# State product behind the scores, the square of x later, and one-element gelu and silu activations ahead of their blocks, in an eight-core decoder layer

## The chip, the cores and the metric

The kernel runs on the 8 cores of one Trainium2 chip. Each core takes one prompt of 2048 tokens and 16 sampling sequences of 8 tokens; the cores don't talk to each other. The metric is the device time of the slowest core in microseconds. Three runs of the kernel before gave 460.05, 461.99 and 462.23 us, median 461.99.

## What is computed

One layer of a decoder in which two groups of heads work side by side on one projection of the normalised input:

```python
h = rms_norm(x, norm_pre);  z = h @ w_in                 # 1024 -> 3584 columns: su sv sg q k v rg
su, sv = gelu(z_su), gelu(z_sv)                          # A: spatial gating in chunks of 128
a_out = silu(z_sg) * (su * (tril(W_s) @ layer_norm(sv) + b_s))
q, k = rotary(z_q), rotary(z_k) * dk**-0.5               # B: retention, 4 heads of 128
o = (scores(q, k) * decay) @ v + (q * w_q) @ S;  S = gamma**128 * S + k.T @ (v * w_kv)
b_out = silu(z_rg) * group_norm(o)
mix = concat(a_out, b_out) @ w_out
x = x + rms_norm(mix, norm_post)
x = x + sigmoid(x @ w_ple_gate) * (p @ w_ple_proj)
```

The outputs are x of prompt and samples, the states S, and the normalised sv rows of the samples.

## The kernel before

Each core works on 17 tiles of 128 rows: 16 chunks of its prompt, and one tile with all its sample rows, which stands at position 8. All weights lie in SBUF as bf16. The first four tiles go through the projections together while the weights arrive; position 4 comes next, and from position 5 to 15 a loop runs, one position p after another, with a written-out order for every engine. Position 16 (LAST) has its own code. The engines meet only through semaphores, and each engine works off its own list in order.

In the loop three tiles are in flight: p is projected, u = p - 1 gets its output projection, w = p - 2 its gate and the last residual. Position p reads so on each engine:

- TensorE: z(q), gate(w), sgu(u), ple(w), z(k), mixtr(u) (transposes, L621 and L623), z(v), out_half(u, 0), qktr(p) (transposes, L537 and L539), state(p) (L554), out_half(u, 1), scores(p), z(sv), o(p), z(su), z(rg), z(sg), x1tr(u) (transposes, L644). z(...) is L529: 8 matmuls of 512 columns into one of two PSUM banks, which is why z(q) waits for rga of the position before, z(rg) for sva and z(sg) for sua. Ahead of state stands a wait for yg(w), which frees banks G[2] and G[3]. At positions 9 to 14 up to three state_sample groups (L604) update sample states; the first of them waits for vm, masked copies that VectorE makes.
- ScalarE: th(w) (tanh), mixTa(u), vb(p), qkTa(p) (L995, copies the transposes of q and k out of PSUM), sbf (L1000, bf16 copy of S), sq2(u) (L1010, square of the mix with its sum), sva (L956, gelu), sua (L963, gelu), sq(p + 1) (L939, square of the next tile's x with its sum), rga (L976, silu), sga (silu), x1Ta(u). Ahead of an activation that needs another table a table load is put automatically, and it runs when the waits of that activation are met.
- VectorE: rab(q), bias, mixa(u), yg(w), rab(k), y(w), S(p) (L1270), sc(p) (L1257), gn(p) (L1279), x1(u) (ends with the cast of L1323), ln(p), ot(p), vx(p).
- GpSimd: susg(u) (L1606), mixb(u), rot(q), xTc(p + 1), pT(p + 1) (L1633), rot(k) (L1575), vh(p) (L1584), rstd2(u), grs(p), lnrs(p), norm(p + 1) (L1562 to L1568, four small operations that turn the sum of sq into the row scales). At p = 6 and 7 it also issues eight transfers of sample states each (L1637): three ahead of rot(k), three behind vh, two behind norm.
- SyncE issues the loads of x, its transpose, p and the rotary table for p + 1, and the store of y(p - 2).

vb, sva and the other evictions of position p read the row scales that norm(p) wrote. o(p) reads the bf16 state that sbf wrote at the prompt tile before.

Of the kernel before, what the change touches and what calls it, by code (L numbers as in the profile page):

```python
# [9 lines left out]
AF = mybir.ActivationFunctionType  # L10
# [4 lines left out]
NCH = 16  # L15
# [46 lines left out]
for _i, (_n, _c, _s, _e) in enumerate(PIECES):  # L62
# [11 lines left out]
        "xtA sq vb qkTa sva sua rga sga sbf mixTa sq2 x1Ta th castA "  # L74
# [57 lines left out]
def build_program():  # L132
# [29 lines left out]
    with stack:  # L162
# [294 lines left out]
        def tensor_program(e):  # L457
# [355 lines left out]
            for p in range(5, LAST):  # L813
# [22 lines left out]
                e.wait_ge(sem["yg"], w + 1)  # L836
                if not T[p].sample:
                    state(p)
                if len(ups) > 2:
                    state_sample(ups[2])  # L840
                out_half(u, G[1], 1)
                scores(p, G[2])
                z(p, "sv")
# [70 lines left out]
        def scalar_program(e):  # L914
# [82 lines left out]
            def sbf(t):  # L997

                e.wait_ge(sem["S"], t + 1)
                e.activation(out=Sbf[(t + 1) % 2][:], in_=Sst[:], func=AF.Copy).then_inc(sem["sbf"], 1)  # L1000

            def mixTa(p):
                e.wait_ge(sem["mixtr"], p + 1)
                e.activation(out=T[p].A, in_=PTv, func=AF.Copy).then_inc(sem["mixTa"], 1)  # L1004
# [118 lines left out]
            for p in range(5, LAST):  # L1123
                u, w = p - 1, p - 2
                th(w, PAIR_A)
                mixTa(u)
                vb(p, zb(p, "v"))
                qkTa(p)
                if not T[p].sample and T[p].t < NCH - 1:
                    sbf(T[p].t)  # L1130
                sq2(u, PAIR_A)
                sva(p, zb(p, "sv"))
                sua(p, zb(p, "su"))
                sq(p + 1)
                rga(p, zb(p, "rg"))
                sga(p, zb(p, "sg"))
                x1Ta(u)
            p, u, w = LAST, LAST - 1, LAST - 2
# [35 lines left out]
        def vector_program(e):  # L1174
# [298 lines left out]
            for p in range(5, LAST):  # L1473
# [14 lines left out]
                if not T[p].sample:  # L1488
                    S(p)
                else:  # L1490
                    qm()
                if len(ups) > 2:
                    usd(ups[2])
                sc(p, G[2])
                if T[p].sample:
                    x1(u, PAIR_A)
                    ln(p)
                    vx(p)
                    gn(p, G[4])
                else:  # L1500
                    gn(p, G[4])
                    x1(u, PAIR_A)
                    ln(p)
                    ot(p, G[4])
                    vx(p)
# [51 lines left out]
        def gpsimd_program(e):  # L1557
# [140 lines left out]
            for p in range(5, LAST):  # L1698
# [4 lines left out]
                rot(p, "q")  # L1703
                xTc(p + 1)
# [19 lines left out]
                norm(p + 1)  # L1724
# [10 lines left out]
            rot(p, "q")  # L1735
            rot(p, "k")
# [104 lines left out]
```

## Time and profile before

| | before |
|---|---|
| median of 3 runs | 461.99 us |
| the profiled execution | 461.9 us |
| its span (slowest of 8 cores, 453.7 to 460.0) | 460.0 us |
| TensorE busy (matmuls) | 409.9 us, 89% |
| VectorE busy | 312.4 us, 68% |
| ScalarE busy | 235.8 us, 51% |
| GpSimd busy | 227.0 us, 49% |
| loop, positions 5 to 15 | 134.91 to 414.77 |
| position 16 and the end | 45.23 us |

The span counts from the first to the last instruction of one core; the execution's own time is 1.9 us above it. Position p begins where TensorE starts z(q): 134.91 (p = 5), 162.30, 185.62, 215.74, 245.28, 271.71, 295.90, 319.90 (p = 12), 343.91, 367.92, 391.45 (p = 15), 414.77 (p = 16). A busy share is an average over stages; a gap is read from the stretch in which it lies.

### The profile page before, as it was taken

What the parts mean: (1) busy time and instruction counts of PE and PEld (TensorE: products, weight loads), DVE (VectorE), ACT (ScalarE), POOL (GpSimd) and SP (SyncE); (2) the same over time, 40 slices, a digit from 0 to 9 for tenths busy, and PEclk for the clock granted to TensorE, in tenths of its full rate; (3) what the DMA queues carried; (4) which work ended last, traced back from release to release, by engine and by line L of the source; (5) the groups of instructions that cost most, each with busy time, mean ns of one, the idle gap of its engine ahead of it and who ended that gap; (6) DMA issues with size and microseconds to landing.
All of it is one profiled execution on the core that took longest, in us unless ns stands there. A gap on an engine that the chain in (4) does not pass through costs nothing.

```text
span 460.0 us, 8583 instructions; the slowest of 8 cores (453.7 to 460.0 us)
## 1 busy us (share of the span) xinstructions
PE 409.9 (89%) x2528; PEld 204.1 (44%) x2528; DVE 312.4 (68%) x662; ACT 235.8 (51%) x311; POOL 227.0 (49%) x316
## 2 busy tenths in 40 slices
PE   4797986998797999869699899999999999999984
PEld 4333443454443454334355445454544544445532
DVE  2496899657774475537456877777778686757656
ACT  4446975684423646327154363737282737363542
POOL 0753366736504285583735455463727272736530
PEclk9999999899999899989999999999999999999998
DMA  8999989975047309356215763536260705010202
GB/s 220 319 310 319 327 246 289 286 239 161 19 143 217 110 2 219 33 121 109 24 48 175 206 179 96 174 112 188 87 207 1 228 2 184 1 48 0 70 0 92
DMA packets 48940, 66.83 MB, mean 145 GB/s; under 512 B 11136, under 2 KB 32640, under 8 KB 48896
## 3 DMA queue, kind: packets, MB, share of 16 engines
q1 hardware_dynamic: 40448, 64.20, 45.1%
q0 software_dynamic: 8448, 2.10, 5.2%
q8 instruction: 21, 0.34, 0.3%
q14 instruction: 23, 0.19, 0.1%
HBM read 54.75 MB, written 13.63 MB: 149 GB/s over the span
## 4 chain that ended last, share of the span: by engine, by line
PE 45%; DMA 20%; DVE 12%; POOL 10%; issue 8%; SPq 2%; ACT 1%; POOLq 0%; DVEq 0%; ACTq 0%
PE ps_z L529 22%; DMA s_stage<-w_in 8%; PE ps_g L637 7%; PE ps_g L658 5%; DMA s_pst<-pT 3%; DMA s_ba<-w_in 2%; DMA yp<-s_x 2%; DMA s_xst<-w_gate 2%; DMA s_xst<-w_ple 1%; DVE s_ba L1318 1%; DVE s_stat L1279 1%; DVE s_tmp L1296 1%; DMA s_su<-st 1%; PE ps_z L503 1%; PE ps_g L670 1%
## 5 line engine op out<-in xcount | busy, mean ns | idle before, releaser
L529 PE MATMUL ps_z<-s_win,s_xt 128*128 128x512 bf16 x672 | 158.5, 382 | 1.2 <-ACT s_ba L1020 0.5
L529 PEld LDWEIGHTS ps_z<-s_win,s_xt 128*128 128x128 bf16 x672 | 62.7, 98 | 74.7 <-issue 9.4
L637 PE MATMUL ps_g<-s_wout,s_xt 128*128 128x512 bf16 x240 | 57.6, 387 | 1.3 <-DVE s_ba L1318 1.3
L658 PE MATMUL ps_g<-s_wgate,s_xt 128*128 128x512 bf16 x224 | 50.6, 379 | 2.4 <-DVE s_ba L1318 2.4
L1020 ACT ACTIVATE s_ba<-ps_g 128x1024 f32<-128x1024 f32 x14 | 14.3, 1024 | 53.8 <-PE ps_g L658 50.9
L503 PE MATMUL ps_z<-s_win,s_xt 128*128 128x512 bf16 x128 | 31.7, 394 | 4.8 <-ACT s_tmp L956 1.9
L637 PEld LDWEIGHTS ps_g<-s_wout,s_xt 128*128 128x128 bf16 x240 | 22.7, 99 | 28.1 <-issue 3.7
L658 PEld LDWEIGHTS ps_g<-s_wgate,s_xt 128*128 128x128 bf16 x224 | 21.9, 98 | 28.4 <-issue 2.5
L1004 ACT ACTIVATE s_xt<-ps_t 128x1024 bf16<-128x1024 bf16 x16 | 16.4, 1024 | 34.9 <-PE ps_t L623 34.9
L1575 POOL TENSOR_TENSOR s_kr<-s_tmp 128x512 bf16<-128x512 f32 x15 | 21.4, 1423 | 20.2 <-DVE s_tmp L1220 20.1
L1590 POOL TENSOR_SCALAR s_stat<-s_stat 128x1 f32<-128x1 f32 x17 | 4.5, 263 | 52.9 <-DVE s_stat L1228 52.9
L1270 DVE SCALAR_TENSOR_TENSOR s_Sst<-s_Sst,ps_g 128x128 f32<-128x128 f32 x60 | 13.2, 282 | 24.4 <-PE ps_g L554 24.4
L995 ACT ACTIVATE s_qk<-ps_t 128x1024 bf16<-128x1024 bf16 x15 | 15.3, 1021 | 26.2 <-PE ps_t L539 26.2
L1305 DVE TENSOR_TENSOR ps_g<-ps_g,s_cf 128x512 f32<-128x512 f32 x17 | 11.8, 697 | 22.2 <-PE ps_g L613 22.2
L1617 POOL TENSOR_SCALAR s_stat<-s_stat 128x1 f32<-128x1 f32 x15 | 4.7, 315 | 42.3 <-ACT s_xt L1010 37.0
L1279 DVE BATCH_NORM_STATS2 s_stat<-ps_g 128x6 f32<-128x128 f32 x64 | 14.2, 284 | 15.6 <-PE ps_g L568 15.6
L1296 DVE TENSOR_SCALAR s_tmp<-ps_g,s_stat 128x128 f32<-128x128 f32 x64 | 21.9, 404 | 4.2 <-POOL s_stat L1600 3.6
L1318 DVE SCALAR_TENSOR_TENSOR s_ba<-ps_g,s_stat,s_gpost 128x1024 f32<-128x1024 f32 x15 | 18.9, 1263 | 5.4 <-POOL s_stat L1619 5.4
L1333 DVE TENSOR_TENSOR s_x<-s_x,s_ba 128x1024 f32<-128x1024 f32 x15 | 22.1, 1473 | 0.4
L956 ACT ACT_TABLE_LOAD x13 | 16.7, 1283 | 10.4 <-PE ps_z L529 10.4
L1606 POOL TENSOR_TENSOR s_su<-s_su,s_tmp 128x512 f32<-128x512 f32 x17 | 21.5, 1268 | 0.5 <-ACT s_tmp L991 0.5
L1612 POOL TENSOR_TENSOR s_kr<-s_tmp 128x512 bf16<-128x512 f32 x16 | 20.8, 1299 | 1.1 <-ACT s_tmp L976 0.7
(218 smaller groups left out, 840.0 us busy)
## 6 DMA issues: line engine op xcount, KB each, us to landing
s_stage<-w_in SPq DMA_DIRECT2D x17, 512.0 KB, 11.3
s_x<-x SPq DMA_DIRECT2D x16, 512.0 KB, 5.9
yp<-s_x SPq DMA_DIRECT2D x14, 512.0 KB, 3.0
s_xst<-xT SPq DMA_DIRECT2D x13, 512.0 KB, 5.4
s_ba<-w_in SPq DMA_DIRECT2D x7, 512.0 KB, 11.4
s_ba<-w_out SPq DMA_DIRECT2D x6, 512.0 KB, 5.5
s_stage<-st SPq DMA_DIRECT2D x10, 256.0 KB, 4.2
ss_out<-s_stage SPq DMA_DIRECT2D x10, 256.0 KB, 5.8
```

The source lines that it names most:

```text
L503: m = e.matmul(out=bank, lhsT=T[p].A[:, k, :], rhs=win[:, k, nb * 512:(nb + 1) * 512], start=(k == 0), stop=(k == 7))
L529: m = e.matmul(out=Z[n % 2], lhsT=T[p].A[:, k, :], rhs=win[:, k, nb * 512:(nb + 1) * 512], start=(k == 0), stop=(k == 7))
L637: m = e.matmul(out=bank, lhsT=c.A[:, k, :], rhs=wout[:, k, n * 512:(n + 1) * 512], start=(k == 0), stop=(k == 7))
L658: m = e.matmul(out=pair[:, n * 512:(n + 1) * 512], lhsT=c.A[:, k, :], rhs=wgate[:, k, n * 512:(n + 1) * 512], start=(k == 0), stop=(k == 7))
L956: e.activation(out=c.sv, in_=bank, func=AF.Gelu_apprx_tanh, scale=c.rstd).then_inc(sem["sva"], 1)
L1279: m = e.bn_stats(out=c.gst[h], in_=o4[:, h, :])
L1296: m = e.tensor_scalar(out=c.ot[:, h * 128:(h + 1) * 128], in0=o4[:, h, :], scalar1=c.gmv[h][:, 0:1], scalar2=c.grs[:, h:h + 1], op0=ALU.su ...
L1318: e.scalar_tensor_tensor(out=BA[0][:], in0=pair, scalar=c.rstd2, in1=gpost[:], op0=ALU.mult, op1=ALU.mult).then_inc(sem["bt"], 1)
L1333: e.tensor_tensor(out=c.X, in0=c.X, in1=BA[1][:], op=ALU.add).then_inc(sem["y"], 1)
L1575: e.tensor_tensor(out=c.QR if b == "q" else c.KR, in0=TMP[2 * (n % 2)][:], in1=TMP[2 * (n % 2) + 1][:], op=ALU.add).then_inc(sem["rot"], 1)
L1606: e.tensor_tensor(out=c.SU, in0=c.SU, in1=c.sg, op=ALU.mult).then_inc(sem["susg"], 1)
L1612: e.tensor_tensor(out=c.KRB, in0=c.ot, in1=c.g2, op=ALU.mult).then_inc(sem["mixb"], 1)
```

## The change

On TensorE the state product and the wait for yg(w) go from ahead of out_half(u, 1) to behind it: the wait ahead of scores, the product behind scores. On VectorE S follows sc. On ScalarE sbf goes from behind qkTa to ahead of rga, sq(p + 1) to the end of the position, and two one-element activations are added, a gelu ahead of sq2 and a silu behind sua; they write a column that nobody reads. On GpSimd norm(p + 1) leaves the end of position p and stands as norm(p) behind rot(q) of its own position.

```diff
 tensor, loop:
                 qktr(p)
-                e.wait_ge(sem["yg"], w + 1)
-                if not T[p].sample:
-                    state(p)
                 if len(ups) > 2:
                     state_sample(ups[2])
                 out_half(u, G[1], 1)
+                e.wait_ge(sem["yg"], w + 1)
                 scores(p, G[2])
+                if not T[p].sample:
+                    state(p)
                 z(p, "sv")
 scalar:
+            def table(func, n):
+
+                if n > 0:
+                    e.wait_ge(sem["tab"], n)
+                e.activation(out=stat[4][:, 63:64], in_=cfs("ident")[:, 0:1], func=func).then_inc(sem["tab"], 1)
 scalar, loop:
                 qkTa(p)
-                if not T[p].sample and T[p].t < NCH - 1:
-                    sbf(T[p].t)
+                table(AF.Gelu_apprx_tanh, 2 * (p - 5))
                 sq2(u, PAIR_A)
                 sva(p, zb(p, "sv"))
                 sua(p, zb(p, "su"))
-                sq(p + 1)
+                table(AF.Silu, 2 * (p - 5) + 1)
+                if not T[p].sample and T[p].t < NCH - 1:
+                    sbf(T[p].t)
                 rga(p, zb(p, "rg"))
                 sga(p, zb(p, "sg"))
                 x1Ta(u)
+                sq(p + 1)
 vector, loop:
-                if not T[p].sample:
-                    S(p)
-                else:
+                if T[p].sample:
                     qm()
                 if len(ups) > 2:
                     usd(ups[2])
                 sc(p, G[2])
+                if not T[p].sample:
+                    S(p)
 gpsimd, loop:
                 rot(p, "q")
+                if p > 5:
+                    norm(p)
                 xTc(p + 1)
...
                     lnrs(p)
-                norm(p + 1)
 gpsimd, LAST:
             rot(p, "q")
+            norm(p)
             rot(p, "k")
```

## Rows read from the trace of the kernel before

**Rows 1.** Stretches: length, busy PE, PEld, DVE, ACT, POOL, clock, DMA share, GB/s.

```profile
162.30:185.62 23.32, 22.86 (x140) 11.35 (x141) 15.34 (x33) 12.63 (x17) 16.69 (x24) 1.00 0.63 113
185.62:215.74 30.12, 24.80 (x141) 11.87 (x141) 15.49 (x33) 12.68 (x17) 18.84 (x26) 0.94 0.57 97
...
319.90:343.91 24.01, 23.94 (x152) 11.97 (x153) 18.29 (x45) 12.66 (x17) 11.98 (x18) 1.00 0.48 145
```

**Rows 2.** TensorE's waits, 130 to 460 us: us in total, times, longest.

```profile
PE ps_t L621 <- POOL s_kr L1612: 5.8, 3, 3.6
PE ps_t L537 <- POOL s_kr L1575: 5.7, 2, 3.0
PE ps_g L554 <- POOL s_vh L1584: 1.7, 5, 0.4
...
PE ps_g L604 <- DVE s_stage L1352: 1.3, 1, 1.3
```

**Rows 3.** Time line, TensorE, position 6: start, us, line, operation, count, idle.

```profile
174.26 0.38 PE L537 MATMUL ps_t<-s_identb,s_qr 128*128 128x128 bf16 x4
174.49 0.39 PE L539 MATMUL ps_t<-s_identb,s_kr 128*128 128x128 bf16 x4
175.26 0.38 PE L554 MATMUL ps_g<-s_vh,s_kr 128*128 128x128 bf16 x4 [0.39 <-POOL s_vh L1584]
...
179.61 5.54 PE L529 MATMUL ps_z<-s_win,s_xt 128*128 128x512 bf16 x24
184.98 0.61 PE L644 MATMUL ps_t<-s_identb,s_qk 128*128 128x128 bf16 x8
185.62 1.89 PE L529 MATMUL ps_z<-s_win,s_xt 128*128 128x512 bf16 x8
```

**Rows 4.** Chain of waits, one z block of position 11: start, us, what.

```profile
335.88 1.73 PE ps_z L529 x8
```

**Rows 5.** Time line, ScalarE, position 6, and last two of position 8.

```profile
174.97 1.02 ACT L995 ACTIVATE s_qk<-ps_t 128x1024 bf16<-128x1024 bf16 x1 [1.54 <-PE ps_t L539]
176.87 0.63 ACT L1000 ACTIVATE s_Sbf<-s_Sst 128x512 bf16<-128x512 f32 x1 [0.87 <-DVE s_Sst L1270]
...
179.40 1.28 ACT L956 ACT_TABLE_LOAD   x1 [0.82 <-PE ps_z L529]
180.70 0.69 ACT L956 ACTIVATE s_tmp<-ps_z,s_stat 128x512 f32<-128x512 f32 x1
...
183.50 1.28 ACT L976 ACT_TABLE_LOAD   x1 [0.18 <-PE ps_z L529]
...
241.84 0.19 ACT L939 ACTIVATION_READ_ACCUMULATOR s_qk<-s_x 128x1 f32 x1
242.05 1.28 ACT L976 ACT_TABLE_LOAD   x1
```

**Rows 6.** Time line, VectorE, position 6: start of gn, end of x1.

```profile
179.88 0.89 DVE L1279 BATCH_NORM_STATS2 s_stat<-ps_g 128x6 f32<-128x128 f32 x4 [1.48 <-PE ps_g L568]
...
183.85 0.69 DVE L1323 CAST s_qk<-s_x 128x1024 bf16<-128x1024 f32 x1
```

**Rows 7.** Time line, GpSimd: positions 6, 7, and norm at position 8's end.

```profile
169.75 0.40 POOL L1633 CAST s_pt<-s_pst 128x256 bf16<-128x256 f32 x1
...
186.63 0.19 POOL L1562 TENSOR_SCALAR s_stat<-s_stat 128x1 f32<-128x1 f32 x1
...
188.40 0.86 POOL L1637 DMA_DIRECT2D s_su<-st  x1
192.20 0.75 POOL L1637 DMA_DIRECT2D s_su<-st  x1 [2.94 <-issue]
...
197.63 1.38 POOL L1633 CAST s_pt<-s_pst 128x256 bf16<-128x256 f32 x1
...
248.15 0.19 POOL L1562 TENSOR_SCALAR s_stat<-s_stat 128x1 f32<-128x1 f32 x1
...
249.47 1.26 POOL L1606 TENSOR_TENSOR s_su<-s_su,s_tmp 128x512 f32<-128x512 f32 x1
```

More of the change, by code:

```diff
@@ L73 @@
         "xt z_q z_k z_v z_sv z_su z_rg z_sg qk sc u o sgu mixtr out x1tr gate ple qp us "
-        "xtA sq vb qkTa sva sua rga sga sbf mixTa sq2 x1Ta th castA "
+        "xtA sq tab vb qkTa sva sua rga sga sbf mixTa sq2 x1Ta th castA "
         "identb xtD rab bns ln svn vx scd S gns gagg ot bias mixa bt xs x1 yg y castD qm vm usd "
```

## The prediction

> **What bounds the kernel now.** The table of stretches comes first, cut where each loop position p starts with its q projection on TensorE [rows 1]. Position 12 takes 24.01 us with TensorE busy for 23.94 at full clock, so from p = 10 on TensorE is the bound and only a gap on it can be won. Position 6 takes 23.32 with 22.86 busy; position 7 takes 30.12 with 24.80 busy, and 0.94 of the clock instead of 1.00. So there are two kinds of time to look for: slivers at every position, and large holes at p = 5, 7, 8 and 9.
>
> The view of TensorE's waits names the holes [rows 2]: 5.8 us on GpSimd's mixb (the transposes of L621), 5.7 on its rot of k (L537), 1.7 in five waits on its vh (L554), 1.3 on VectorE's vm (L604). The time line of position 6 shows the slivers [rows 3 to 5]. Four transposes start every 0.23 us (174.26, 174.49), so state could have started at 174.71 and did at 175.26: 0.55 lost to vh. The 24 matmuls of z(su), z(rg) and z(sg) start at 179.61; at 1.73 per eight they are through at 184.79, and x1tr starts at 184.98: 0.19 lost inside, because z(rg) waits for sva, whose table load began only when z(sv) was done (179.40). Eight transposes from 184.98 end at 185.43, and z(q) starts at 185.62: 0.19 lost to rga, whose load ran from 183.50 to 184.78, with 0.69 for the activation behind it (185.47).
>
> **The order on TensorE.** State goes behind out_half 1 and scores. vh then has 1.73 + 0.23 us more and is never late: 0.55 falls away at the five positions of rows 2 (their wait is 0.39 at most in that view, 1.7 in all, and each carries some 0.16 more until the matmuls flow, so 1.7 to 2.7, I take 2.5). The wait for yg(w) moves with scores; it guards banks that yg read long before. What is late next: scores wants qkTa, which ends at 174.97 + 1.02 = 175.99 in position 6, while out_half 1, started at 174.71, ends at 176.44: 0.45 us of cover. With state sample updates the same groups run in another order, and nothing waits on them there.
>
> On VectorE S changes places with sc. sc and S now follow each other behind scores, and 2.2 us of z(sv) and o follow scores and state on TensorE before gn has anything to do [rows 4, 6]; both pass through SBUF or PSUM tiles of 512 columns, for which ScalarE's rows show 0.6 to 0.7, so they end in time. sbf may be late since only the next tile's o reads it: cost nothing.
>
> **The order on ScalarE.** Clock it from the end of qktr (t = 0, 174.71). qkTa ends at 1.28, the gelu load (1.28) at 2.57, and the one-element activation costs between 0.19 (the accumulator's read of one column) and 0.63 (sbf, 512 columns), near the former as it has one column [rows 5]: 2.8. sq2 (1024 columns as qkTa, so 1.02, and 0.19 for its accumulator) then ends at 4.0. rstd2 on GpSimd, two small operations of the kind of which norm's four take 1.32 to 1.77, follows within 0.9. TensorE is through with out_half 1, scores, state, z(sv) and o at 1.73 + 0.45 + 1.73 + 0.45 = 4.35; gn starts 0.27 later, as at 179.61 and 179.88, and its first part takes 0.89, so x1 can't want rstd2 before 5.5: 0.6 of cover. z(sv) ends at 3.9, so sva runs from 4.0 to 4.7, and z(rg) wants it at 6.1. That wait is gone. sua ends about 0.8 after z(su); counted from the start of z(su) that is 2.5, the silu load ends at 3.8, the one element at 4.0, sbf at 4.65, and rga at 5.3 (z(rg) is ready at 3.5). z(q) can start at 3 x 1.73 + 0.45 = 5.63. That wait is gone too, with 0.3 us of cover. The number of loads stays: there is no load at sq between two gelu and silu activations now, so a square runs under either.
>
> What limits x1tr then is x1 on VectorE: gn starts at 179.88 and the cast ends at 183.85 + 0.69 = 184.54, TensorE would be there at 184.79 [rows 6]. Cover 0.2 us, so the 0.38 per position are to be had, barely. They count where TensorE carries the time on: p = 9 to 15, 7 x 0.38 = 2.7 us. At p = 5 to 7 they are eaten by the next position's wait on GpSimd, whose chain starts from o and not from z(q).
>
> **norm and sq.** sq(p + 1), moved behind x1Ta, lies in the wait of ScalarE for the gate matmuls, and norm needs its sum only after rot(q) of the next position. norm costs 1.77 us beside VectorE's work (186.63 to 188.40) and 1.32 alone (248.15 to 249.47) [rows 7]. At p = 6 GpSimd gets to susg and mixb 1.8 earlier, then waits for rab(q), runs rot and norm, and reaches xTc as before, within 0.4: nothing. At most positions this is beside TensorE's work.
>
> It is on the path at p = 7 and 8. There two state loads are issued behind norm, the second 3.80 us after the first (188.40, 192.20), which I read as its queue waiting for the first transfer, since earlier ones had long landed. Both move up by 1.8, mixb with them, and with it the wait at the transposes of L621 (5.8 us in three, so some 3.6 of it at p = 7 and 8). But rot(k) stays behind the same GpSimd work, norm included: TensorE comes 1.8 earlier to qktr and waits 1.8 longer. What is left over is this: pT took 1.38 us at p = 7 (197.63), against 0.40 at p = 6 (169.75). It ran beside VectorE's y, which hangs on mixa and so on susg; 1.8 us earlier, y runs beside norm (at most 0.45 dearer, as above), and pT is back at 0.40. So rot(k) gains 0.5 (0.98 less 0.45) to 0.98 at each of p = 7 and 8, 1.1 to 2.0 in all. At p = 8 the gain goes on through sq2, x1, gn, ot and vm to the wait of L604 at p = 9, which needs sq2 no later: there the new gelu load eats up to some 0.5. Bounds for the whole of this part: nothing, if y meets pT again or the queue's wait is not tied to the issue; 3.6, if the transposes' gain were kept. I take 1.8.
>
> **The sum.** 2.5 + 2.7 + 1.8 = 7.0 us. The profiled execution took 461.9 us for a span of 460.0, and the median of the three runs is 461.99, so both give 455.0. Its own range, by the bounds above: 1.7 + 1.4 + 0 = 3.1 to 2.7 + 4.2 + 3.6 = 10.5, so 451.5 to 458.9 (1.4: half of 2.7, if x1's 0.2 of cover is short; 4.2: 11 positions).
>
> **A rule that speaks against it.** The load ends at 180.68 and sva starts at 180.70. At p = 8 the silu load starts at 242.05, where the accumulator's read had ended at 242.03, with no wait between [rows 5]. So a switch costs 1.28 us here and 0.02 around it.
>
> The Trainium skill (ScalarE: Activation LUTs, What ACT_TABLE_LOAD costs) gives 1283 ns for the load and about 1380 ns for a drain, some 2.66 us per switch. The load's time agrees with these rows; the drain does not show in them. By 2.66 the silu switch would end late enough for TensorE to wait, and the sum would become the rival that follows.
>
> **The rivals.** (1) Slower: a switch costs more ahead of its block than the load's 1.28. Place: rga behind the silu switch. From 0.3 us more per switch z(q) waits, from about 0.7 (0.3 and the 0.38 now lost) a position is longer than before. At twice the load's time rga ends at 6.6, z(q) starts 1.1 late, 0.7 us worse than now at each of 11 positions: 8 us, and x1, held up by sq2, hides in it. Less 2.5 for state, and with GpSimd's gain lost: 467.5. Against it speak the 0.02 us of [rows 5]. Chance 0.06.
>
> (2) GpSimd's part gives nothing, or TensorE's clock takes it. The wait at qktr of p = 7 becomes one of some 5 us, where there were two. Position 7 lost 0.06 x 30.12 = 1.8 us to the lower clock, so the chip answered such holes with 1.2 GHz already. One more such stretch costs 1.8 us: 456.8; without the p = 7 and 8 gain as well 458.6. I name it 457.5, chance 0.25.
>
> (3) The slivers stay: x1, with its cover of 0.2, or qkTa is late, and only state's wait is won while p = 7 and 8 give back a little. 462.0 - 2.5 + 1.8 = 461.3. For it speaks that the covers are thin (0.2, 0.3, 0.45 and 0.6); against it, that all are there. Chance 0.11.
>
> (4) More than I count: the early mixb keeps TensorE's clock up at p = 8 and 1.8 us more are won: 453.2. Chance 0.08, and the forecast, 455.0, has 0.50.
>
> **How the numbers follow.** 0.5% is 2.3 us, about what a measurement of this kernel can tell from no change. Forecast, (2) and (4) lie beyond it: 0.50 + 0.25 + 0.08 = 0.83 faster, from which I move 0.02 to no change for the upper end of (2). (3) gives 0.11 and 0.13 in all is the same. (1) gives 0.06. The range leaves out (1), (3) and the lower tail of the forecast: 451.8 to 459.4.
>
> **What would show it.** In the profile of the changed kernel: no waits of L554 on vh; both table loads with the idle before them gone from z(sv) and z(rg); 24.01 of position 12 down to 23.6 and 23.32 of position 15 down to 22.4; at p = 7 the wait at L621 under 0.3 and that at L537 near 5; pT at 0.4 at p = 7 and 8. It is wrong if the load is followed by idle time, if x1tr waits for x1 at each position, or if rot(k) at p = 7 comes as late after o(6) as before.

## The result and the profile after

The changed kernel takes 454.82 us, the median of four runs: 453.66, 453.89, 455.75 and 485.87. In the last the cores of one die had a lower clock, so the ratio and all rows below leave it out; without it the median is 453.89. The kernel before takes 461.02 beside it (459.93, 460.05, 461.99 and 462.23). The ratio is 0.986, with an interval of 0.982 to 0.990: faster, by more than the 0.5% that can be told apart. Forecast were 455.0 and a range of 451.8 to 459.4.

The profiled execution took 455.75 us. The head of its page:

```profile
span 454.2 us, 8626 instructions; the slowest of 8 cores (447.8 to 454.2 us)
...
PE 403.8 (89%) x2528; PEld 205.3 (45%) x2528; DVE 324.7 (71%) x662; ACT 237.6 (52%) x333; POOL 222.8 (49%) x316
```

VectorE is busy for 324.7 us, where it was for 312.4, and nothing was added to its work. That needs a reason.

Where the time went is seen by loop position. A position again runs from the start of z(q) to the next one, in us; ranges are over the cores, and a single number holds on all cores to 0.1 (p = 9 of the kernel after: 24.8 to 25.1). Where a trace lacks the first matmul record of a position, its 0.22 is added:

| | p6 | p7 | p8 | p9 | p10 | p12 | p14 | p15 |
|---|---|---|---|---|---|---|---|---|
| before | 23.32 | 29.1-30.6 | 29.1-29.5 | 26.42 | 24.19 | 24.01 | 23.54 | 23.32 |
| after | 24.18 | 28.3-30.0 | 28.4-28.6 | 24.76 | 23.74 | 23.62 | 22.75 | 22.65 |

Positions 11 and 13 are as 12; p = 5 differs by core in both, with the DMA transfers beside it, by more than the kernels differ. Two entries are surprises: p = 6 is 0.86 longer, where the forecast had it shorter, and p = 9 is 1.65 shorter, four times its forecast.

Positions 7, 8 and 12 in the table of stretches (columns as in [rows 1]):

```profile
185.72:215.71 29.99, 25.54 (x143) 12.67 (x141) 15.46 (x32) 12.95 (x19) 18.16 (x25) 0.89 0.56 97
215.71:244.25 28.54, 24.41 (x200) 12.51 (x197) 15.59 (x30) 12.32 (x18) 15.32 (x23) 1.00 0.15 29
316.36:339.98 23.62, 23.62 (x156) 12.06 (x153) 20.02 (x44) 12.85 (x19) 11.83 (x17) 1.00 0.51 157
```

In position 12 TensorE is busy for all of the 23.62. TensorE's waits, beside [rows 2]:

```profile
PE ps_t L537 <- POOL s_kr L1583: 8.7, 4, 4.3
PE ps_t L621 <- POOL s_kr L1620: 2.7, 3, 2.2
PE ps_t L537 <- POOL s_stage L1583: 1.9, 1, 1.9
```

The five waits for vh (L554) are gone, and so is the one of L604 for vm. The wait for mixb (L621) fell from 5.8 to 2.7, and the one for rot(k) (L537) rose from 5.7 to 10.6 in its two rows: part of one became the other, as foretold.

TensorE's time line of position 6, beside [rows 3]:

```profile
175.31 0.38 PE L537 MATMUL ps_t<-s_identb,s_qr 128*128 128x128 bf16 x4 [1.69 <-POOL s_kr L1583]
...
180.10 5.34 PE L529 MATMUL ps_z<-s_win,s_xt 128*128 128x512 bf16 x24
185.28 0.61 PE L644 MATMUL ps_t<-s_identb,s_qk 128*128 128x128 bf16 x8
185.72 1.46 PE L529 MATMUL ps_z<-s_win,s_xt 128*128 128x512 bf16 x6
```

The view ends within the last row, which therefore counts six of eight matmuls. From z(su) to the next z(q) it takes 5.62, where it took 6.01: the 0.39 of slivers is gone. But there is a new wait of 1.69 at qktr ahead of it. ScalarE, beside [rows 5]:

```profile
176.01 1.02 ACT L995 ACTIVATE s_qk<-ps_t 128x1024 bf16<-128x1024 bf16 x1 [3.34 <-PE ps_t L539]
177.05 1.28 ACT L1006 ACT_TABLE_LOAD   x1
178.35 0.20 ACT L1006 ACTIVATE s_stat<-s_cf 128x1 f32<-128x1 f32 x1
...
179.91 0.69 ACT L956 ACTIVATE s_tmp<-ps_z,s_stat 128x512 f32<-128x512 f32 x1 [0.36 <-PE ps_z L529]
...
182.79 1.28 ACT L1006 ACT_TABLE_LOAD   x1
184.09 0.20 ACT L1006 ACTIVATE s_stat<-s_cf 128x1 f32<-128x1 f32 x1
...
184.72 0.67 ACT L976 ACTIVATE s_tmp<-ps_z,s_stat 128x512 f32<-128x512 f32 x1
```

Both loads start the moment that the engine is free, and the real activations find their table there: sva waits 0.36 for its matmuls and for nothing else, and rga follows sbf, its own one-element activation and the load with no gap.

### The profile page after: what moved, and what is told of

The parts are those of the page before. It is cut to its first block, busy times and chain, and to the rows that moved or that the text cites. A ratio compares the mean times of both kernels' runs of the same rounds, so it can differ in the third digit from the quotient of the medians.

```text
span 454.2 us, 8626 instructions; the slowest of 8 cores (447.8 to 454.2 us)
## 1 busy us (share of the span) xinstructions
PE 403.8 (89%) x2528; PEld 205.3 (45%) x2528; DVE 324.7 (71%) x662; ACT 237.6 (52%) x333; POOL 222.8 (49%) x316
## 4 chain that ended last, share of the span: by engine, by line
PE 48%; DVE 14%; DMA 13%; POOL 10%; issue 9%; ACT 4%; SPq 1%; POOLq 0%; DVEq 0%; ACTq 0%
PE ps_z L529 21%; PE ps_g L637 8%; DMA s_stage<-w_in 6%; PE ps_g L658 6%; DMA s_pst<-pT 3%; DMA s_stage<-w_out 2%; PE ps_z L503 2%; DMA s_x<-x 2%; DVE s_ba L1326 2%; DVE s_stat L1287 2%; POOL s_kr L1583 1%; PE ps_g L670 1%; DVE s_tmp L1304 1%; POOL s_qr L1583 1%; PE ps_g L604 1%
## 5 line engine op out<-in xcount | busy, mean ns | idle before, releaser
L529 PE MATMUL ps_z<-s_win,s_xt 128*128 128x512 bf16 x672 | 155.7, 380 | 0.5 <-ACT s_ba L1026 0.5
L1265 DVE TENSOR_TENSOR s_sc<-ps_g,s_dd 128x512 bf16<-128x512 f32 x14 | 9.7, 690 | 39.0 <-PE ps_g L546 39.0
L503 PE MATMUL ps_z<-s_win,s_xt 128*128 128x512 bf16 x128 | 30.1, 379 | 6.2 <-ACT s_tmp L976 2.6
L637 PEld LDWEIGHTS ps_g<-s_wout,s_xt 128*128 128x128 bf16 x240 | 22.7, 100 | 27.5 <-issue 3.1
L658 PEld LDWEIGHTS ps_g<-s_wgate,s_xt 128*128 128x128 bf16 x224 | 21.9, 98 | 27.7 <-issue 1.8
L995 ACT ACTIVATE s_qk<-ps_t 128x1024 bf16<-128x1024 bf16 x15 | 15.3, 1021 | 29.4 <-PE ps_t L539 29.4
L1006 ACT ACT_TABLE_LOAD x22 | 28.2, 1283 | 0.4
L1583 POOL TENSOR_TENSOR s_qr<-s_tmp 128x512 bf16<-128x512 f32 x15 | 19.3, 1284 | 18.0 <-DVE s_tmp L1228 18.0
L1583 POOL TENSOR_TENSOR s_kr<-s_tmp 128x512 bf16<-128x512 f32 x15 | 21.2, 1414 | 5.3 <-DVE s_tmp L1228 5.2
L1620 POOL TENSOR_TENSOR s_kr<-s_tmp 128x512 bf16<-128x512 f32 x16 | 22.7, 1418 | 1.4 <-DVE s_tmp L1304 0.8
```

The costliest lines, as they stand in the source:

```text
L503: m = e.matmul(out=bank, lhsT=T[p].A[:, k, :], rhs=win[:, k, nb * 512:(nb + 1) * 512], start=(k == 0), stop=(k == 7))
L529: m = e.matmul(out=Z[n % 2], lhsT=T[p].A[:, k, :], rhs=win[:, k, nb * 512:(nb + 1) * 512], start=(k == 0), stop=(k == 7))
L637: m = e.matmul(out=bank, lhsT=c.A[:, k, :], rhs=wout[:, k, n * 512:(n + 1) * 512], start=(k == 0), stop=(k == 7))
L658: m = e.matmul(out=pair[:, n * 512:(n + 1) * 512], lhsT=c.A[:, k, :], rhs=wgate[:, k, n * 512:(n + 1) * 512], start=(k == 0), stop=(k == 7))
L1006: e.activation(out=stat[4][:, 63:64], in_=cfs("ident")[:, 0:1], func=func).then_inc(sem["tab"], 1)
L1583: e.tensor_tensor(out=c.QR if b == "q" else c.KR, in0=TMP[2 * (n % 2)][:], in1=TMP[2 * (n % 2) + 1][:], op=ALU.add).then_inc(sem["rot"], 1)
```

## Where position 6 lost and position 9 won

GpSimd and VectorE in position 6 of the kernel after, beside [rows 6, 7]:

```profile
162.30 0.56 POOL L1600 TENSOR_TENSOR s_stat<-s_stat,s_mhalf 128x1 f32<-128x1 f32 x1
162.82 1.27 POOL L1614 TENSOR_TENSOR s_su<-s_su,s_tmp 128x512 f32<-128x512 f32 x1
164.05 1.45 POOL L1620 TENSOR_TENSOR s_kr<-s_tmp 128x512 bf16<-128x512 f32 x1
167.39 1.27 POOL L1583 TENSOR_TENSOR s_qr<-s_tmp 128x512 bf16<-128x512 f32 x1 [1.89 <-DVE s_tmp L1228]
...
170.04 1.04 POOL L1634 CAST s_xt<-s_xst 128x1024 bf16<-128x1024 f32 x1
```

```profile
163.09 1.28 DVE L1246 TENSOR_SCALAR s_tmp<-s_tmp,s_stat 128x512 f32<-128x512 f32 x1
164.48 1.57 DVE L1254 TENSOR_TENSOR s_vx<-s_tmp,s_gln 128x512 bf16<-128x512 f32 x1
```

and in the kernel before:

```profile
162.66 0.56 POOL L1592 TENSOR_TENSOR s_stat<-s_stat,s_mhalf 128x1 f32<-128x1 f32 x1
...
165.09 1.26 POOL L1606 TENSOR_TENSOR s_su<-s_su,s_tmp 128x512 f32<-128x512 f32 x1
...
168.76 1.04 POOL L1626 CAST s_xt<-s_xst 128x1024 bf16<-128x1024 f32 x1
```

```profile
163.46 0.54 DVE L1238 TENSOR_SCALAR s_tmp<-s_tmp,s_stat 128x512 f32<-128x512 f32 x1
164.10 0.69 DVE L1246 TENSOR_TENSOR s_vx<-s_tmp,s_gln 128x512 bf16<-128x512 f32 x1
```

Before, norm's one-column operations lay beside vx, and susg began when vx was done. Now susg and mixb start earlier and meet vx. Its first operation, begun under a susg that lasts until 164.09, ends 0.28 after it; the second, begun under a mixb that lasts until 165.50, ends 0.55 after it. The first is 0.74 longer than before, where 1.00 of susg was left when it began; the second is 0.88 longer, where 1.02 of mixb was left. Together they take 1.62 longer, rab(q) on VectorE ends at 167.24, and rot(q) waits 1.89 for it. Clocked from the start of the last operation of lnrs (L1592, now L1600), xTc starts after 7.74 and before it did after 6.10: 1.64 later, and rot(k) and qktr with it. rot(q) itself starts 5.09 after lnrs, and before it did after 4.89; the rest is norm, which now stands behind it. With vx as short as before, susg and mixb, begun sooner, would have made room for norm.

Over the whole kernel vx's two lines are busy for 33.4 us (15.4 and 18.0), where they were for 20.7 (9.4 and 11.3). With 1.6 less for vm, below, that is 11.1 of VectorE's 12.3 us. Most of it has cover, position 6 has none.

The Trainium skill (SBUF — State Buffer, SBUF: two separate sides) says that VectorE, for an operation with two SBUF inputs or in a two-port mode, and GpSimd share a port pair that is an exclusive lock for a whole instruction, so that the other "fully blocks". These rows agree: the 0.74 and 0.88 added are near the 1.00 and 1.02 that were left of GpSimd's instruction.

Position 9 is the same thing the other way round. vm there, before and after:

```profile
252.37 2.68 DVE L1352 TENSOR_SCALAR s_stage<-s_vh,s_cf 128x512 bf16<-128x512 bf16 x4
```

```profile
251.72 1.14 DVE L1360 TENSOR_SCALAR s_stage<-s_vh,s_cf 128x512 bf16<-128x512 bf16 x4
```

Before, its four operations lay beside rot(q) and xTc (from 251.92 and 253.14 on). After, norm stands between these two, vm lies beside its one-column operations, and xTc begins at 253.40, when vm is done. What follows vm on VectorE is 1.5 earlier.

## The experiments

All have eight cores and the same inputs; each ratio is to the kernel before on the same chip. The runs were on several chips, so two runs are compared by their ratios and lengths and not by their microseconds. The lengths in the table are as above:

| | ratio | interval | p6 | p7 | p8 | p9 | p12 | p15 |
|---|---|---|---|---|---|---|---|---|
| the change | 0.986 | 0.982-0.990 | 24.18 | 28.3-30.0 | 28.5 | 24.76 | 23.62 | 22.65 |
| 1 state order | 1.020 | 1.017-1.024 | 24.08 | 28.3-30.6 | 27.9-29.0 | 27.5-27.7 | 25.30 | 24.43 |
| 2 the same, sbf last | 0.994 | 0.992-0.997 | 22.77 | 27.6-29.6 | 29.1-29.4 | 26.2-26.4 | 24.01 | 22.77 |
| 3 one-element acts | 0.999 | 0.996-1.002 | 23.25 | 29.0-30.6 | 29.4 | 27.04 | 23.93 | 23.25 |
| 4 norm and sq | 0.997 | 0.994-0.999 | 24.72 | 28.6-30.0 | 28.1 | 24.88 | 24.01 | 23.32 |
| 5 change less acts | 0.992 | 0.989-0.995 | 24.18 | 28.6-29.8 | 28.0-28.3 | 24.78 | 24.01 | 22.77 |
| 6 three loads per round | 1.008 | 1.005-1.012 | 23.75 | 27.2-30.1 | 27.2-27.4 | 26.1-26.8 | 25.28 | 23.75 |
| 7 norm first | 0.990 | 0.987-0.994 | 23.40 | 27.0-29.0 | 29.5 | 26.6-27.3 | 23.62 | 22.38 |
| 8 susg behind vx | 0.982 | 0.979-0.985 | 23.94 | 28.5-29.6 | 28.6 | 24.8-25.3 | 23.62 | 22.40 |
| 9 loads behind vh | 0.972 | 0.969-0.975 | 22.85 | 24.7-25.1 | 28.5-29.1 | 24.76 | 23.62 | 22.65 |
| 10 eighth load late | 0.972 | 0.968-0.976 | 23.59 | 24.3-25.5 | 26.1-28.4 | 24.82 | 23.62 | 22.64 |
| 11 = 10 and 8 | 0.972 | 0.968-0.976 | 23.35 | 23.4-25.9 | 25.9-28.7 | 24.4-24.8 | 23.62 | 22.40 |
| 12 seventh and eighth apart | 0.967 | 0.964-0.971 | 22.60 | 22.86 | 26.5-28.2 | 24.4-25.6 | 23.62 | 22.39 |

### 1. The order of state alone

The kernel before with the new order of state and scores on TensorE and of S and sc on VectorE; ScalarE as before.

```diff
-                e.wait_ge(sem["yg"], w + 1)
-                if not T[p].sample:
-                    state(p)
...
                 out_half(u, G[1], 1)
+                e.wait_ge(sem["yg"], w + 1)
                 scores(p, G[2])
+                if not T[p].sample:
+                    state(p)
```

> The kernel before with the state product and S moved behind scores and sc, nothing else. Theory A (the five waits for vh were on the path, 0.55 us each at positions 5, 6, 7 and 15, 0.39 at 14): no wait of the state product is left, position 15 goes from 23.32 to 22.77 and position 12 stays at 24.0; 2.6 us in all, ratio about 0.994. Rival (the wait only moves to the scores or the next wait on GpSimd): position 15 stays at 23.3, ratio 1.000.

Measured: 470.86 us, 1.020 [1.017, 1.024]. It is slower by 2%, and neither of the two outcomes named in advance came. The largest wait of TensorE is a new one, for sva, at ten positions; ScalarE's time line of one of them shows why:

```profile
PE ps_z L529 <- ACT s_tmp L956: 12.6, 10, 1.7
```

```profile
367.42 0.63 ACT L1000 ACTIVATE s_Sbf<-s_Sst 128x512 bf16<-128x512 f32 x1 [2.94 <-DVE s_Sst L1270]
367.95 1.01 ACT L1010 ACTIVATE s_xt<-ps_g 128x1024 bf16<-128x1024 f32 x1
...
370.36 0.69 ACT L956 ACTIVATE s_tmp<-ps_z,s_stat 128x512 f32<-128x512 f32 x1
```

sbf, the copy of the state, still stands ahead of sq2 on ScalarE and now waits 2.94 for a later S; behind it are queued sq2, the gelu load and sva, and z(rg) waits 1.33 for sva. That a copy which only the next tile reads costs nothing is true of its reader, not of what is queued behind it.

### 2. The same with sbf at the end of the position

```diff
                 qkTa(p)
-                if not T[p].sample and T[p].t < NCH - 1:
-                    sbf(T[p].t)
                 sq2(u, PAIR_A)
...
                 x1Ta(u)
+                if not T[p].sample and T[p].t < NCH - 1:
+                    sbf(T[p].t)
```

> The kernel before with the state product behind the scores and S behind sc, and with sbf at the end of the position on ScalarE instead of ahead of sq2. Theory A (the order alone cost 1.3 us per position only because sbf stood ahead of sq2, the gelu load and sva and waited for the later S; with sbf out of that queue the five waits for vh are won): position 12 at 24.0, position 15 at 22.8, 2.6 us shorter than before, ratio 0.994. Rival (the later S or the scores cost by themselves): position 12 stays above 24.3 and the ratio above 1.00.

Measured: 458.54 us, 0.994 [0.992, 0.997]. Positions 6 and 15 are 0.55 shorter, 14 is 0.40, 10 is 0.11 and 12 nothing; the rest of the 2.6 lies in p = 5 to 9. The wait of L554 is gone from the view of waits, and none has taken its place. That is the part on state, at its forecast size, and it shows that sbf's place is what made run 1 slow.

### 3. The one-element activations alone

The kernel before with `table` and its two calls, sq(p + 1) and sbf where they were.

```diff
+                table(AF.Gelu_apprx_tanh, 2 * (p - 5))
                 sq2(u, PAIR_A)
...
                 sq(p + 1)
+                table(AF.Silu, 2 * (p - 5) + 1)
                 rga(p, zb(p, "rg"))
```

> The kernel before with the two one-element activations alone; the square of x stays ahead of the silu one, sbf stays where it was. Theory A (each sliver is the wait for a load behind its block): the gelu sliver of 0.19 goes, the silu one stays, since the square now ends just as z(rg) does and load and one-element activation (0.2) follow it; position 12 from 24.0 to 23.8, 1.3 to 2.1 us in all, ratio 0.996. Rival B (a switch costs more ahead of its block than the load's 1.28): positions get longer than 24.0, ratio over 1.00.

Measured: 460.64 us, 0.999 [0.996, 1.002]. z(rg) no longer waits (the 24 matmuls take 5.34), but rga is still late: sq(p + 1), 1.05 and 0.19, stands between sua and the load, so position 12 gains 0.08 and not 0.39:

```profile
339.97 1.28 ACT L1006 ACT_TABLE_LOAD   x1
```

```profile
342.18 1.89 PE L529 MATMUL ps_z<-s_win,s_xt 128*128 128x512 bf16 x8 [0.16 <-ACT s_tmp L976]
```

The silu load has to be there by the end of z(rg), and it starts too late. The activations and sq's move are one edit: neither wins the sliver alone.

The gelu load also costs something: p = 9 is 0.62 longer than before. With the load ahead of sq2, rstd2 of p = 8 starts 3.70 after the start of qkTa where it did after 3.00, and the wait of L604 for vm, 1.30 before, is 1.92. That is the price of up to 0.5 which the prediction put on this load. In the changed kernel that wait is gone, and nothing is paid (p = 9: 24.76 with the loads, 24.78 without them in run 5).

### 4. norm and sq alone

The kernel before with norm behind rot(q) and sq behind x1Ta.

```diff
                 rot(p, "q")
+                if p > 5:
+                    norm(p)
                 xTc(p + 1)
...
-                norm(p + 1)
```

> The kernel before with the square of x at the end of the position and norm behind rot of q, nothing else. Theory A (susg and mixb, now 1.8 us earlier, run beside VectorE's two vx operations, which then take 1.3 and 1.6 us instead of 0.54 and 0.69; and norm, now beside vm, leaves it fast): position 6 gets 2 us longer (25.3), 7 and 8 about 0.8 and 1.0 shorter, 9 about 1.4 shorter (25.0), 10 to 15 unchanged; about 1 us shorter in all, ratio 0.997. Rival (position 6 got longer for its state loads or for the new order of TensorE): position 6 stays at 23.3.

Measured: 460.03 us, 0.997 [0.994, 0.999]. The balance hides two large terms: p = 6 is 1.40 longer, p = 8 some 1.3 and p = 9 1.54 shorter. So both surprises of the changed kernel come from this part. Position 12 (24.01) has none of it: TensorE is the bound there.

### 5. The change without the one-element activations

```diff
-                table(AF.Gelu_apprx_tanh, 2 * (p - 5))
...
-                table(AF.Silu, 2 * (p - 5) + 1)
```

> The changed kernel without the two one-element activations. Theory A: both slivers come back, 0.38 us at each of positions 9 to 15 (position 12 from 23.62 to 24.0, 15 from 22.65 to 23.0), 2.7 us longer than the changed kernel, ratio about 0.992 against the kernel before. Rival (the square of x, not the load, made the second sliver): only 0.19 comes back per position, position 12 at 23.8.

Measured: 456.94 us, 0.992 [0.989, 0.995]. p = 10 gives back 0.34, p = 11 to 13 0.39 each, p = 14 0.40, p = 15 0.12, and p = 6 and 9 nothing (under 0.02). The term was 0.38 each at seven positions, 2.7 us; with these rows it is 2.0. Its size is right where TensorE is bound; p = 9 is not, and at p = 15 a wait of 0.16 at qktr, which comes of the slow vx, takes part of it.

### 6. A third load per round

The change with a one-element Exp between sua and the one-element silu, so that the silu switch costs a load more.

```diff
+                table(AF.Exp, 3 * (p - 5) + 1)
-                table(AF.Silu, 2 * (p - 5) + 1)
+                table(AF.Silu, 3 * (p - 5) + 2)
```

> The changed kernel with one more one-element activation, an exponential, between sua and the one-element silu, so that ScalarE switches its table twice there, 1.28 + 0.2 us more. It measures the slower rival of the prediction, a switch of twice the load's time. Theory A (cover of z of q behind the silu switch is 0.3 us): rga ends some 1.5 us later and z of q waits 1.2 us at every position; position 12 at 24.8, position 15 at 23.8, about 9 us longer than the changed kernel, ratio about 1.005. Rival (the switch lies beside other work with more room than 0.3 us): position 12 stays at 23.6.

Measured: 466.44 us, 1.008 [1.005, 1.012]; by the ratios that is 10.3 above the changed kernel.

```profile
PE ps_z L529 <- ACT s_tmp L976: 12.4, 10, 1.5
```

```profile
369.23 1.28 ACT L1006 ACT_TABLE_LOAD   x1
...
370.80 1.28 ACT L1006 ACT_TABLE_LOAD   x1
```

The switch is dearer by 1.57 (369.23 to 370.80) and positions 11 and 13 by 1.37 (23.62 to 24.99): so rga had 0.2 of cover, where the forecast had 0.3. Position 12 is 1.66 longer (25.28) on all cores: there 0.37 passes ahead of the second load in place of 0.08, and why stays open. Positions 6 and 8 are shorter than in the changed kernel, so the added time lies where TensorE is the bound. This is the place of the first rival. It had such a position 0.7 longer than before the change; positions 11 and 13 are 0.98 longer, but it counted 11 positions, and its 467.5 (5.5 above the kernel before) is near the 3.8 above it that this run took. Only its condition did not come true.

The Trainium skill (ScalarE: Activation LUTs, What ACT_TABLE_LOAD costs) gives some 1380 ns of drain beside the load. In the loop of the changed kernel each load starts 0.02 after the instruction ahead of it, and an activation 0.01 after the load. Here the second load starts 0.29 after the end of the first, with a one-element activation of 0.20 between. The measurement decides: no drain is seen.

### 7. norm ahead of susg

The change with norm ahead of susg and mixb, behind the two state loads: vx gets its free stretch back.

```diff
                 if p > 5:
+                    norm(p)
                     susg(u)
                     mixb(u)
                 rot(p, "q")
-                if p > 5:
-                    norm(p)
```

> The changed kernel with norm of the position ahead of susg on GpSimd, behind the state loads. Theory A (what runs on GpSimd beside VectorE's 32-bit SBUF operations sets their length): the two vx operations are back at 0.54 and 0.7 us, position 6 gets 0.7 shorter (23.5); vm at position 9 runs beside rot of q and takes 2.5 us and more again instead of 1.1, so position 9 gets 1.5 longer (26.3); 10 to 15 unchanged; 0.8 us longer than the changed kernel in all. Rival (only the order of waits counts): vx stays long and position 9 unchanged.

Measured: 457.01 us, 0.990 [0.987, 0.994].

```profile
165.53 0.69 DVE L1254 TENSOR_TENSOR s_vx<-s_tmp,s_gln 128x512 bf16<-128x512 f32 x1
...
252.55 2.98 DVE L1360 TENSOR_SCALAR s_stage<-s_vh,s_cf 128x512 bf16<-128x512 bf16 x4
```

vx is back at 0.54 and 0.69, p = 6 at 23.40 and p = 15 at 22.38. vm is back at 2.98, and p = 9 at 26.6 to 27.3. One move turns both surprises off, so both hang on what GpSimd runs beside those operations. That GpSimd's wide operations, and not norm's place as such, make vx slow is what run 8 tests. Position 6 does not come down to the 22.77 of run 2, since norm now waits 1.30 for sq.

### 8. susg waits for vx

The change with one wait more on GpSimd, ahead of susg, norm where the change has it.

```diff
                 if p > 5:
+                    e.wait_ge(sem["vx"], u + 1)
                     susg(u)
```

> The changed kernel with a wait of susg for vx of the same tile, so that GpSimd does not run susg and mixb beside vx. Theory A (susg and mixb beside vx make it 2.85 instead of 1.23 us long): vx back at 0.54 and 0.69 us, rab of q ends 1.6 us sooner, GpSimd reaches norm 0.5 us sooner, position 6 at 23.6 instead of 24.18, all others as in the changed kernel; 0.6 us less. Rival (vx is long for another cause): its operations stay at 1.3 and 1.6 us and position 6 gets longer.

Measured: 453.29 us, 0.982 [0.979, 0.985].

```profile
162.35 1.27 POOL L1614 TENSOR_TENSOR s_su<-s_su,s_tmp 128x512 f32<-128x512 f32 x1 [1.84 <-DVE s_vx L1254]
...
164.80 1.27 POOL L1583 TENSOR_TENSOR s_qr<-s_tmp 128x512 bf16<-128x512 f32 x1
```

p = 15 is 22.40, and p = 9 keeps its gain on seven cores (24.8; 25.3 on the slowest). The interval touches that of the change, so the gain is read from the positions, 0.24 at p = 6 and 0.25 at p = 15, and not from the total. vx is back at 0.54 and 0.69, but p = 6 gives back only 0.24 of the 0.6 expected. Clocked again from lnrs (159.95), rot(q) starts after 4.85, where the changed kernel had 5.09: 0.24 as well. susg starts after 2.40, and before the change after 2.43, so a wait for vx takes the place of norm there, and norm's 1.3 stays on the path behind rot(q). What the kernel before had was norm for nothing: beside vx there is room for small operations and not for wide ones.

### 9. The state loads behind vh

The change with all six loads of a position behind vh; the two at the head of the next one where they were.

```diff
-                if SPOS - 3 < p < SPOS:
-                    for b in range(n + 2, n + 5):
-                        q_state(b)
                 rot(p, "k")
                 vh(p)
                 if SPOS - 3 < p < SPOS:
-                    for b in range(n + 5, n + 8):
+                    for b in range(n + 2, n + 8):
                         q_state(b)
```

> The changed kernel with the three state loads of positions 6 and 7 that stood ahead of rot of k issued behind vh. Theory A (the wait of the transposes of q and k at positions 6 and 7 is GpSimd's queue, 2.3 us of it for these three issues): the wait of 1.7 at position 6 goes (22.5), that of 4.3 at position 7 falls to 2.0, position 7 gets 2.3 us shorter, or up to 4 where the lower clock goes too; 4.0 to 5.8 us less than the changed kernel, ratio 0.974 to 0.978. Rival (the loads only move the queue, and rstd2 behind them is late): position 6 or 7 no shorter, ratio 0.986 as the changed kernel.

Measured: 447.99 us, 0.972 [0.969, 0.975]. GpSimd's issues at p = 7, and TensorE's waits:

```profile
197.35 4.57 POOL L1645 DMA_DIRECT2D s_stage<-st  x6
```

```profile
PE ps_t L537 <- POOL s_kr L1583: 4.3, 4, 2.0
```

Three issues, 2.34 together, stood ahead of rot(k), which now follows pT at once. The longest wait of qktr falls from 4.3 to 2.0, and the granted clock of the position is 1.00 on all cores, where the changed kernel has 0.88 to 0.94. p = 7 is down by 3 to 5, more than the 2.34 taken away. p = 6 is 1.33 shorter: its wait at qktr, 1.69, is 0.17 here, so the three issues also decided how much of the slow vx was felt. p = 8, where no load stands ahead of rot(k), does not change.

### 10 and 11. The eighth load at the position's end

Seven loads behind vh and the eighth at the position's end; 11 adds the wait of run 8.

```diff
                 vh(p)
                 if SPOS - 3 < p < SPOS:
                     for b in range(n + 2, n + 8):
                         q_state(b)
+                    q_state(n)
...
                 if SPOS - 3 < p < SPOS:
-                    q_state(n)
                     q_state(n + 1)
```

> The changed kernel with seven of the eight state loads of positions 6 and 7 behind vh and only the last at the position's end. Theory A (the eighth issue waits for the transfer of the seventh, 3.7 us after it, so it need not wait if that lies far back): the 2.6 us of idle ahead of the eighth issue go, susg at positions 7 and 8 starts some 3.5 us earlier, the waits at mixtr and qktr of positions 7 and 8 are gone or under 0.5; position 7 at 23.0, position 8 at 25, some 5.5 us less than with all three loads merely behind vh, ratio 0.960. Rival (the queue takes its 2.7 us at each eighth issue wherever it stands, or seven loads make rstd2 late): positions 7 and 8 as with the loads behind vh, 24.8 and 28.6, ratio 0.972.

> The same spread of the state loads, and susg waiting for vx of its tile. Theory A: position 15 at 22.4 as with that wait alone, position 6 at 22.5, 0.5 us less than the spread alone, ratio 0.959. Rival (with the loads gone from the path, susg is needed earlier and its wait costs): positions 7 and 8 longer than with the spread alone.

Measured: 450.43 us, 0.972 [0.968, 0.976], and 450.12 us, 0.972 [0.968, 0.976]: no better than run 9. GpSimd in run 10:

```profile
179.80 0.80 POOL L1645 DMA_DIRECT2D s_su<-st  x1
...
189.33 0.87 POOL L1645 DMA_DIRECT2D s_su<-st  x1 [2.22 <-issue]
```

GpSimd comes to the eighth at 187.1, 7.3 us behind the start of the seventh, and still waits 2.22; the sixteenth waits 3.08 (0.15 to 3.76 over cores and runs). These loads, most of them in bursts, land 8.6 us after their issue:

```profile
s_su<-st POOLq DMA_DIRECT2D x4, 128.0 KB, 8.6
```

This is the view of the DMA issues (KB each, median us from issue to landing); the same row of the changed kernel has 4.5. The traces also tell when the seventh load has landed: here at 188.93, and the eighth issue starts at 189.33, 0.40 later. In the changed kernel it is 190.25 and 190.65, again 0.40. It is 0.40 for every eighth and sixteenth issue that idled over 0.5, on all cores of all fourteen kernels (215 of 224 issues, idle 0.5 to 3.8). The other nine came 0.9 to 8.8 after that landing and idled 0.15 at most. So the issue waits until the seven before it have landed, and seven in one burst land later than one alone (9.1 after the issue of the seventh here, 3.3 in the changed kernel). It also costs something new: rstd2, now behind seven issues, is late at 180.67, and x1tr waits for x1.

### 12. Seventh and eighth far apart

Position 6 issues seven loads (six behind vh, one at its end), position 7 six behind vh and one at its end, position 8 two behind vh; with the wait of run 8.

```diff
                 vh(p)
+                for b in {6: [2, 3, 4, 5, 6, 7], 7: [1, 10, 11, 12, 13, 14], 8: [8, 9]}.get(p, []):
+                    q_state(b)
...
                 if SPOS - 3 < p < SPOS:
-                    q_state(n)
-                    q_state(n + 1)
+                    q_state({6: 0, 7: 15}[p])
```

> The changed kernel with six state loads behind vh of position 6, the seventh at its end, the eighth to thirteenth behind vh of position 7, the fourteenth at its end and the last two behind vh of position 8, and susg waiting for vx. Theory A (an eighth issue waits until the seventh transfer has landed, 3.7 us after its issue where it is alone and some 9 where seven stand in one burst): with a dozen us between the seventh and the eighth, no load waits at positions 6 and 7, susg follows the one issue of 0.9 us at once, the waits of mixtr and qktr at positions 7 and 8 fall under 1 us in sum; position 7 at 22.8, position 8 at 25.2, ratio 0.959. Rival (the wait comes with each eighth issue, whatever has landed): it shows at the first issue behind vh of position 7 and makes rstd2 late there, position 7 stays at 24.8 or above, ratio 0.970.

Measured: 445.14 us, 0.967 [0.964, 0.971]; it beats both kernels, by 3.3% and by some 2%.

```profile
184.31 0.86 POOL L1645 DMA_DIRECT2D s_su<-st  x1
...
196.13 0.86 POOL L1645 DMA_DIRECT2D s_su<-st  x1
...
220.95 0.85 POOL L1645 DMA_DIRECT2D s_stage<-st  x1
224.37 0.75 POOL L1645 DMA_DIRECT2D s_stage<-st  x1 [2.57 <-issue]
```

```profile
183.30:206.20 22.90, 22.42 (x139) 11.31 (x140) 15.73 (x33) 12.80 (x19) 17.60 (x24) 1.00 0.69 120
206.20:234.00 27.80, 25.53 (x192) 12.88 (x194) 18.15 (x31) 11.98 (x18) 16.11 (x24) 0.94 0.29 44
```

The stretches begin 0.4 late: the positions start at 182.94, 205.80 and 234.00. The eighth issue, 11.8 us behind the seventh, does not wait; only the sixteenth does, close behind the fifteenth, and behind vh and rot(k). Positions 6 and 7 are bound by TensorE (22.86 at p = 7, where 22.8 was expected). Position 8 is not, and 25.2 was expected: after a wait of 2.06 at qktr the eight matmuls of out_half 1 take 3.34 in place of 1.89. The granted clock over them is 0.56, so most of them ran at the lower of the clock's two levels:

```profile
220.14 0.45 PE L537 MATMUL ps_t<-s_identb,s_qr 128*128 128x128 bf16 x4 [2.06 <-POOL s_stage L1583]
...
220.81 3.34 PE L637 MATMUL ps_g<-s_wout,s_xt 128*128 128x512 bf16 x8
```

Three of the eight cores do not show this, though they wait 2.06 there too (core 3): their clock is 1.00 in p = 8, which takes 26.5, and p = 9 is 1 us longer. Why stays open.

## Why the prediction was right, and where not

The forecast was 7.0 us less. By the ratio 6.5 were won, and 4.5 to 8.5 by its interval. Its terms did not all come out.

**state.** Forecast 2.5, by 0.55 at five positions. Run 2 measures 2.6 (1.3 to 3.9 by its interval), with 0.55 at p = 6 and 15. The cover for what is late next held: o waits for nothing new.

**sbf.** "cost nothing": wrong as a statement about the reordering, right only because the same change also moves sbf. Run 1 measures the step's failure, 2.6% between its two places (1.020 against 0.994). The prediction looked at who reads sbf and not at what is queued behind it.

**The slivers.** 0.38 at each of seven positions, 2.7. Run 5 gives 0.39 at the bound ones and 2.0 in all. p12 was forecast at 23.6 and is 23.62. The x1 with its cover of 0.2 was in time: x1tr starts when z(sg) ends. The one-element activation costs 0.20, forecast 0.19.

**norm at p = 6.** "GpSimd [...] reaches xTc as before, within 0.4: nothing" is the step that failed: xTc is 1.64 late. The wait for rab(q) was foreseen, but not that rab(q) itself would be late: the prediction left vx at what it takes with norm beside it and did not look at its new neighbours. Position 6 is 0.86 longer where 0.55 was to be won, 1.4 off: 24.18 against 22.77 in run 2. Keeping vx short is not enough to mend it, as run 8 shows: norm then has no free place left, and 0.24 comes back. The same collision takes 0.25 of p = 15 (22.65, forecast 22.4; 22.40 in run 8).

**norm at p = 7 and 8.** Forecast 1.8 for both. The wait at L621 of p = 7 fell from 1.82 to 0.17 (forecast: under 0.3), and that at L537 rose from 3.04 to 4.28 ("near 5"). pT is back at 0.39. norm costs more than "at most 0.45":

```profile
196.14 1.04 POOL L1573 TENSOR_SCALAR s_stat<-s_cf,s_stat 128x4 f32<-128x4 f32 x1
```

This operation of four columns takes 1.04 beside y and 0.31 alone, so norm is 0.74 dearer. rot(k) comes 0.8 sooner at p = 7 and 0.57 at p = 8, counted from lnrs, about the 0.5 to 0.98 forecast. In run 4, which has this part alone, p = 7 is 0.5 and p = 8 1.3 shorter as means over the cores, 1.8 together, the term's size. Part of it is the clock, which the term did not count. At p = 8 the granted clock was 0.94 on all cores before; it is 1.00 on all in run 4 and on six in the changed kernel, which was rival (4)'s idea. At p = 7 it fell to 0.89 on four cores of the changed kernel, where two had that before, which was rival (2)'s. So the sum met the right size of this term partly by the clock at p = 8.

**The stall at the second load.** "its queue waiting for the first transfer" held: it moved up with the issue (2.79 idle, 190.65), and the "first" of the two is the seventh, on whose landing the eighth waits. Far behind the seventh it does not wait (run 12).

**p = 9.** 1.65 won where the 0.38 of a sliver stood, so 1.3 more. The prediction had the wait of L604 for vm in view, but only as a place to which a gain of p = 8 passes on; it went because vm itself fell from 2.68 to 1.14. Run 7 undoes it with norm's place alone, run 4 has it without the other parts of the change.

So an error of 1.4 at p = 6 and one of 1.3 at p = 9, of one cause and of opposite sign, cancelled, and a total this close owes much to that luck. The rivals: (1) did not occur, and run 6 shows its price to be of the right order; (3) is excluded, the slivers are gone.

## What to carry to other kernels

When an operation is moved within one engine's order, read what then runs beside its neighbours on the other engine that shares SBUF access with it: small operations (one column) beside VectorE's wide ones left these as they were, wide ones cost it most of their remaining length. It can pay a little to make GpSimd wait (0.24 and 0.25 at two positions here). In a queue in program order, an operation that nobody needs soon must not stand, with a wait, ahead of one that is needed soon. Issues of DMAs from GpSimd take time on the path like arithmetic does (0.78 each here); place them behind what TensorE waits for, and leave the seventh time to land before the eighth is issued.

## What the runs showed of the hardware

- GpSimd against VectorE: a 128x512 float32 operation of VectorE from SBUF took 0.54 alone and 1.28 with a GpSimd operation of 1.27 in progress; one with two SBUF inputs 0.69 and 1.57; four bfloat16 operations 1.14 against 2.68 to 3.00. GpSimd loses too: rot(k) took 1.27 alone and 2.24 beside y, an operation of four columns 0.31 and 1.04. Operations of VectorE that read PSUM (rab, 0.68) were not lengthened.
- Loads of 128 KB issued by GpSimd: the eighth and the sixteenth issue idled for up to 3.8 us and started 0.40 after the load before had landed, in 215 of 224 cases; 11.8 us behind the seventh issue, and 8.6 to 8.8 behind its landing, the eighth did not idle.
- A table load can be hoisted by a one-element activation of 0.20 us; the load took 1.28 each time, in the loop with 0.02 ahead of it and 0.01 behind.
